# A bound of 4 MB in place of 8 MB on the weight loads under way

## The diff under test

The general bound from `w_out` on goes from 8 MB to 4 MB. The table of the last transfers is cut after three entries (2, 2.5 and 3 MB), so that the fourth and fifth from the end, which had 4 and 5 MB, take the general 4 MB. The transfers, their order, their sizes and the ring are as before.

```diff
-UNDER_WAY = 8 * MB
-TAIL_UNDER_WAY = [2 * MB, 5 * MB // 2, 3 * MB, 4 * MB, 5 * MB]
+UNDER_WAY = 4 * MB
+TAIL_UNDER_WAY = [2 * MB, 5 * MB // 2, 3 * MB]
```

## The computation

```python
h = rmsnorm(x, norm_mix_pre)
proj = h @ w_in                       # conv branch a, gate; z, x, B, C, dt
u = silu(layernorm(causal_conv31(c_a * sigmoid(c_g))))
y = gated_rmsnorm(ssd(silu(causal_conv4(xbc)), dt) + d * x, z)
x = x + rmsnorm(concat([u, y]) @ w_out, norm_mix_post)
h = rmsnorm(x, norm_ffn_pre)
f = (silu(h @ w_gate) * (h @ w_up)) @ w_down      # FF = 5632
x = x + rmsnorm(f, norm_ffn_post)
```

## Where the time went without the edit

| what | value |
|---|---|
| time, median of 3 runs | 599.94 us (599.7 to 601.84) |
| the profiled execution, span of the slowest core (7) | 598.7 us |
| the profiled execution, spans of the eight cores | 595.4 to 598.7 us |
| PE (TensorE matmul) busy | 365.4 us, 61% |
| DVE, ACT, POOL busy | 65.4, 53.6, 6.0 us |
| weight queue (q1) | 199.63 MB, 97.6% of 16 DMA engines' span |
| chain of waits that ended last | DMA 98% |
| HBM read over the span | 334 GB/s |

### One profiled run, no edit

One profiled execution on the slowest core, in us unless ns is written; L12 is line 12 of the kernel. 1 busy time (PEld: TensorE's weight loads), 2 busy tenths in 40 slices (PEclk: granted clock), 3 DMA queues, 4 the chain that ended last, 5 costly groups with the idle time before them and its releaser, 6 DMA issues.

```text
span 598.7 us, 5935 instructions; the slowest of 8 cores (595.4 to 598.7 us)
## 1 busy us (share of the span) xinstructions
PE 365.4 (61%) x2577; PEld 182.9 (31%) x2577; DVE 65.4 (11%) x124; ACT 53.6 (9%) x108; POOL 6.0 (1%) x26
## 2 busy tenths in 40 slices
PE   3999999999955444643355434556546433554346
PEld 3758558587521111110111001111111212232123
DVE  2241011477300100000000000000000000000001
ACT  3242011221410100000000000000000100000000
POOL 3000000000000000000000000000000000000000
PEclk9999999999986767677767876776676687667767
DMA  8999999999999999999999999999999999999975
GB/s 268 332 342 342 339 340 338 346 349 342 343 345 342 345 342 342 350 343 339 348 332 352 342 340 342 339 343 348 345 339 351 347 338 344 345 337 341 347 272 160
DMA packets 11649, 200.25 MB, mean 334 GB/s; under 512 B 2916, under 2 KB 3172, under 8 KB 3560
## 3 DMA queue, kind: packets, MB, share of 16 engines
q1 hardware_dynamic: 11472, 199.63, 97.6%
q10 hardware_dynamic: 152, 0.24, 0.1%
HBM read 199.60 MB, written 0.26 MB: 334 GB/s over the span
## 4 chain that ended last, share of the span: by engine, by line
DMA 98%; SPq 0%; issue 0%; PE 0%; DVE 0%; ACT 0%; DVEq 0%
DMA ring<-in_w_ffn 44%; DMA ring<-in_w_down 20%; DMA ring<-in_w_glu 13%; DMA ring<-in_w_out 8%; DMA ring<-in_w_z 3%; DMA ring<-in_w_c 3%; DMA ring<-in_w_blocks 3%; DMA ring<-in_w_last 2%; DMA ring<-in_w_end 1%; SPq L341 0%; SPq L331 0%; DVE h_row L767 0%; PE ps L959 0%; ACT sq_work L507 0%; SPq L332 0%
## 5 line engine op out<-in xcount | busy, mean ns | idle before, releaser
L1028 PE MATMUL ps<-ring,h_t 128*32 128x512 f32 (+1 forms) x768 | 129.6, 842 | 133.0 <-DMA ring<-in_w_ffn 133.0
L1028 PEld LDWEIGHTS ps<-ring,h_t 128*32 128x32 f32 x768 | 35.0, 156 | 225.1 <-issue 225.1
L959 PE MATMUL ps<-ring,hid_t 128*32 128x256 f32 x704 | 62.0, 525 | 67.8 <-DMA ring<-in_w_down 66.9
L849 PE MATMUL ps<-x_t,ring 128*128 128x256 f32 x384 | 84.6, 380 | 0.0
L849 PEld LDWEIGHTS ps<-x_t,ring 128*128 128x128 f32 x384 | 72.6, 190 | 12.6 <-issue 2.9
L959 PEld LDWEIGHTS ps<-ring,hid_t 128*32 128x32 f32 x704 | 31.5, 149 | 98.1 <-issue 91.4
L756 DVE TENSOR_TENSOR hidden<-ps,silu_gate 128x512 f32<-128x512 f32 (+1 forms) x3 | 1.9, 647 | 262.0 <-PE ps L1028 262.0
L827 PE MATMUL ps<-ring,x_t 128*64 128x512 f32 x128 | 28.3, 595 | 0.0
L535 ACT ACTIVATE silu_gate<-ps 128x512 f32<-128x512 f32 (+1 forms) x3 | 1.7, 562 | 238.0 <-PE ps L1028 238.0
L959 PE MATMUL ps<-ring,y_t 128*32 128x512 f32 x64 | 12.2, 929 | 11.7 <-DMA ring<-in_w_out 11.7
L639 DVE SCALAR_TENSOR_TENSOR xs_t<-x_pad,par,xs_t 128x256 f32<-128x256 f32 x24 | 11.6, 484 | 45.8 <-ACT x_pad L438 45.2
(11 more groups left out here) (157 smaller groups left out, 139.5 us busy)
## 6 DMA issues: line engine op xcount, KB each, us to landing
ring<-in_w_ffn SPq DMA_DIRECT2D x64, 1024.0 KB, 24.5
ring<-in_w_down SPq DMA_DIRECT2D x40, 1024.0 KB, 24.5
ring<-in_w_ffn SPq DMA_DIRECT2D x32, 768.0 KB, 22.9
ring<-in_w_glu SPq DMA_DIRECT2D x8, 2048.0 KB, 19.3
ring<-in_w_out SPq DMA_DIRECT2D x16, 1024.0 KB, 24.1
ring<-in_w_blocks SPq DMA_DIRECT2D x6, 2048.0 KB, 18.7
ring<-in_w_z SPq DMA_DIRECT2D x4, 2048.0 KB, 19.0
ring<-in_w_c SPq DMA_DIRECT2D x2, 2048.0 KB, 18.3
```

Of the source, the lines that this page charges most:

```text
L849: last = pe.matmul(ps[:, block_bank(m), 0:WIN], w[:, b, k, :], x_t[:, k, :], start=(k == 0), stop=(k == KC - 1))
L959: last = pe.matmul(tile(bank, j)[:, 0:width], chunk, w[:, i, j, b, :], start=(first and i == 0), stop=(final and i == len(chunks) - 1))
L1028: last = pe.matmul(tile(pass_banks(i)[g], j)[:, 0:width], h_t[:, k, :], w[:, g, j, :], start=(k == 0), stop=(k == KC - 1))
```

## Measured

About level: a run takes 0.29% more time than it did.

| | before | after |
|---|---|---|
| time, median of 17 runs each | 600.67 us | 602.45 us |
| ratio, after to before | | 1.0029, 95% interval 1.0018 to 1.0039 |
| profiled execution, spans of the cores | 595.4 to 598.7 us | 595.4 to 600.9 us |

The change costs 0.3%, 1.7 to 1.8 us: small, but clear of the noise. The page after, of core 5, the slowest there: span, weight queue, chain of waits and two kinds of DMA issues.

A forecast was written before the change was run, and what follows sets the result against it. The prediction took the weight stream on the DMA engines to bound the kernel where the change acts. From 599.9 us, 2.5 us of pauses less 0.9 us saved at the end gave 601.5 us, range 597.5 to 611 us.

The forecast's parts named there:

- The stream bounds the kernel and stays nearly full at 4 MB: From w_out on: 148 MB remain, about 450 us at 345 GB/s; with 4 MB, on average a full stream.
- The depth above what hides the issue is only time in the queue: 1 MB loads from w_out on: landing after about 12.3 us instead of 24.5, with 9.2 us still queued at the next issue.
- A bound of 4 MB makes the fast DMA engines pause once, 0.9 us, then two or three times more as the skew grows back, +2.5 us in all, spread over the stream: From w_out on: fast engines, some MB ahead of the slowest, pause about 0.9 us; two to three such losses, about +2.5 us.
- The skew grows back and costs again: Along the stream from w_out on: the 0.9 us pause returns whenever engine skew regrows, within the +2.5 us.
- The drain at the end starts with less skew and saves up to 1 us: End of the weight stream: less skew saves up to 1 us of the hole at 581 us; 0.9 in the sum.
- The sum: Whole kernel: 599.9 + 2.5 - 0.9 = 601.5 us.
- That no steady loss appears and 598 us comes out: Rival, stream and end: skew builds once and seldom, no steady loss, the whole 1.9 us hole at 581 us goes; 598 us.
- That 4 MB keeps the engines 3% short throughout, 613 us: Slow-side rival, whole stream from w_out on: share near 0.97 throughout adds 3% of 450 us; about 613 us.

## Looking back

### Why the prediction was right in size and partly wrong in its place

The forecast was 601.5 us, 1.6 us over the 599.9 us then known. Measured was a ratio of 1.0029, 1.7 to 1.8 us more. Step by step:

- **The stream bounds the kernel and stays nearly full at 4 MB.** Right. From 170 to 550 us a core of the changed kernel moves 130.31 MB and one of the kernel before 130.46, and the slowest core has a DMA share of 1.00 from 200 to 300 us in both. The chain of waits is 98% DMA in both.
- **The depth above what hides the issue is only time in the queue.** Right: 1 MB loads land after 12.3 us in place of 24.5, and the rate stays. It holds down to a point: with 3 MB throughout the kernel took 1.25% more than before, with 2 MB 10.8%.
- **A bound of 4 MB makes the fast DMA engines pause once, 0.9 us, then two or three times more as the skew grows back, +2.5 us in all, spread over the stream.** This is the step that failed. The mechanism was there, but its place was another, and it was only part of the loss. **The main cause of the measured outcome is one gap at the border between the 2 MB loads and `w_out`:** with only the first eight 1 MB transfers there held to 4 MB and the other 149 left at 8 MB, the kernel took 1.0027 (1.0016 to 1.0037) of the time before, as much as the whole change. The prediction never looked at how a bound in bytes falls on loads of two sizes: when a 2 MB load lands there, 2 MB are left in the queues and not 3, and the fast engines, 4.8 us ahead of the slowest on average, run dry: the fastest pauses for 1.5 us, the slowest not at all. From 130 to 170 us the changed kernel moved 13.33 MB a core and the kernel before 13.69, which is 1.05 us at 343 GB/s. Only some 0.36 us of that are empty engines. About 0.7 us were lost from 144 to 156 us with all engines full (share 0.998) and each packet slower, 1.62 us for 1.53; the prediction had no such term, and its cause stays open.
- **The skew grows back and costs again.** In the changed kernel it grew from 2.6 us after the border to 4.7 at the end, and the bytes of the 380 us between show 0.4 us of loss, no more than single profiles scatter. With the border left at 8 MB and 4 MB only behind it, the kernel still took 1.0017 (1.0002 to 1.0033) of before. There the lead stood at 4.6 to 5.1 us from the start and did not grow, as if something held it; but from 170 to 500 us the engines had packets all the time (share 1.000), so it is no pause of the kind the prediction meant. With the end ruled out (next step), this part must lie along the stream; the bytes moved there only hint at it (0.3 to 0.9 us fewer than in three traces with 8 MB there), and how it is lost stays open. The lower end of that interval is nearly none. The two parts need not add up to 1.0029: it may be that little lead is left to lose after the cut at the border, which was not tested.
- **The drain at the end starts with less skew and saves up to 1 us.** The two traces point that way, with a scatter nearly as large: the changed kernel was 1.5 us of bytes behind at 570 us and 0.6 us at 590 us. It isn't a gain by itself. With only the last sixteen 1 MB loads and the tail at 4 MB the time was 1.0000 (0.9991 to 1.0009) of before: the kernel before lowers its bound at the end anyhow, and it makes no difference if that begins sixteen transfers sooner. So part of what is lost at the border is probably only lost earlier than before; that was not measured by itself.
- **The sum.** 2.5 us lost less 0.9 saved gave 1.6 us, beside 1.7 to 1.8 measured. That it meets to 0.2 us is partly luck: the traces show about 1.5 us lost by 570 us, and the saving at the end brings no gain by itself.
- **The rivals.** That no steady loss appears and 598 us comes out was right in its first half, as the lead is cut once and little is lost behind; its time fell, since eight transfers at 4 MB alone cost 0.27%. That 4 MB keeps the engines 3% short throughout, 613 us, fell by the bytes of the steady stretch, 0.1% fewer; a loss of that kind appears at 2 MB (311 GB/s).

A load lands only when its slowest engine is through. The Trainium skill, page "DMA: Bandwidth & Descriptors", section "Why a DMA increments its semaphore by 16 and not by 1", says that a transfer runs on up to 16 DMA engines that finish independently, each adding one to the semaphore. The trace agrees: 16 completions for each transfer, 7.4 us from first to last near the end of the kernel before.

### What to carry to other kernels

Size the bound on loads under way by what is left in the queues when the awaited load lands, not by the bound itself: that rest must cover the lead of the fastest DMA engine over the slowest and the time of a new issue. Here, with a lead of 4.8 us, 6.1 us of queue (2 MB) did not cover them, and 9.2 us (3 MB) left no empty engine. Look at every place where the size of the loads changes, since a bound in bytes leaves least behind the last of the large ones. Where the stream sets the time, compare bytes moved per stretch of two kernels; the DMA share stood at 0.99 to 1.01 over the 40 us in which 1 us was lost, and two thirds of that loss had no empty engine in it.

### What the runs showed of the hardware

- The DMA engines of a core drift apart in a long stream. The mean time from first to last completion of a transfer went from 3.3 us at 20 to 60 us to 7.4 us at 570 to 580 us with 8 MB under way, with 4.9 to 9.6 us between the eight cores from 500 to 550 us.
- The lead that is carried follows what is left in the queues at a landing: 1.1 us with 1 MB (3.1 us of stream), 1.9 us with 2 MB (6.1 us), 4.7 us with 3 MB (9.2 us).
- What a load costs beside its share of the stream can be estimated where the fastest engine ran dry. From the issue of the first `w_out` load to that engine's completion went 5.7 us (the 1.3 and 4.38 us above), of which 2.88 us is its usual time for such a load; 2.8 us are left. The kernels with the first eight transfers at 4 or 3 MB and with 3 MB throughout give 2.9, 2.6 and 2.3 us in the same way. The Trainium skill, page "DMA: Bandwidth & Descriptors", section "Anatomy of one DMA — SWDGE (gpsimd) path", has a fixed cost of about 2.0 us a DMA for loads issued by GpSimd; here SyncE issues them, and the estimates of 2.3 to 2.9 us lie above it.
- The rate can fall with all engines full: 322 GB/s for 342 from 144 to 156 us, just behind the pause, with a share of 0.998 in both kernels.
- The cost of a lower bound is steep: 8 MB none, 4 MB 0.3%, 3 MB 1.25%, 2 MB 10.8%.
- Two sets of runs, on two chips, differed by more than the change does: the kernel before took 600.67 us in one and 598.54 us in the other. Only ratios from one chip's own runs could tell 0.3%.
